# Masked attention between weight tiles: two heads in one step instead of one

### Which function is being tuned?

```python
outs, lses = [], []
for g, (window, dilation) in enumerate(DILATION_GROUPS):
    o_g, lse_g = dilated_window_attention(q_a[:, :, g], k_a[:, :, g], v_a[:, :, g], dilation, window // dilation)
    outs.append(o_g.astype(jnp.float32)); lses.append(lse_g)
mix_w = jax.nn.softmax(jnp.stack(lses, axis=0), axis=0)
o_a = jnp.einsum('gbsh,gbshd->bshd', mix_w, jnp.stack(outs, axis=0))
```

### What was edited?

Attention takes two heads in one step. There are two steps a half, at tiles 65 and 97, instead of four at 65, 84, 97 and 110. The scores of the two heads lie in three banks (those of the first 128 tokens of both heads share S0), the outputs in four, among them the bank TB of the turned chunks, and one group of four transposes turns the outputs. Products, transposes, masks and exponentials are as many as before; the copies of the turned exponentials are one on each of two engines for two heads. Cut:

```diff
-ATT_AT = [65, 84, 97, 110]
+STEP_HEADS = 2
+STEPS = HH // STEP_HEADS
+ATT_AT = [65, 97]
 RET_AT = [123 + 5 * h for h in range(HH)]
 
 EARLY_ROTS = [c for c in ROTS if CHUNKS[c][0] in ("qa", "ka")]
 TURNS = sorted([(READ[c] + 3 + (0 if c in EARLY_ROTS else 3 * t), "chunk", c, t) for c in ROTS for t in range(TOK)]
-               + [(ATT_AT[h] + 13, "head", h, 0) for h in range(HH)])
+               + [(ATT_AT[s] + 13, "head", s, 0) for s in range(STEPS)])
...
+    def scores_at(a, u):
+
+        return (S1 + a, 0) if u else (S0, a * ROW_KEYS[0])
+
+    def output_at(a, u):
+
+        return S1 + a if u else (S0, TB)[a]
...
-        def att_scores(half, h):
+        def att_scores(half, step):
 
             pe.wait_ge(turn_read, half * NT + turn_index("chunk", 2 * NG - 1, 1) + 2)
-            if h:
-                pe.wait_ge(o_norm, half * HH + h)
+            if step:
+                pe.wait_ge(o_norm, half * STEPS + step)
+            elif half:
+                pe.wait_ge(r_read, HH)
+            for a in range(STEP_HEADS):
+                h = step * STEP_HEADS + a
+                for u in range(TOK):
+                    bank, c0 = scores_at(a, u)
+                    pe.matmul(PS[:, bank, c0:c0 + (u + 1) * P], QT[:, 0, h, u * P:(u + 1) * P],
+                              KTT[:, 0, h, 0:(u + 1) * P], start=True, stop=True)
+            for a in range(STEP_HEADS):
+                h = step * STEP_HEADS + a
+                for u in range(TOK):
+                    bank, first = scores_at(a, u)
+                    for g in range(1, NG):
+                        c0 = first + (u + 1) * P + (g - 1) * CM
+                        for c in range(CLASSES):
+                            own = slice(u * P + c * CQ, u * P + (c + 1) * CQ)
+                            mm = pe.matmul(PS[c * CQ:(c + 1) * CQ, bank, c0:c0 + CM], QT[:, g, h, own],
+                                           KTT[:, g, h, c * CM:(c + 1) * CM], start=True, stop=True)
+            mm.then_inc(scored, 1)
+
+        def att_turn(half, step):
+            pe.wait_ge(exped, half * STEPS + step + 1)
             for u in range(TOK):
-                pe.matmul(PS[:, S0 + u, 0:(u + 1) * P], QT[:, 0, h, u * P:(u + 1) * P], KTT[:, 0, h, 0:(u + 1) * P],
-                          start=True, stop=True)
-            for u in range(TOK):
-                for g in range(1, NG):
-                    c0 = (u + 1) * P + (g - 1) * CM
-                    for c in range(CLASSES):
-                        own = slice(u * P + c * CQ, u * P + (c + 1) * CQ)
-                        mm = pe.matmul(PS[c * CQ:(c + 1) * CQ, S0 + u, c0:c0 + CM], QT[:, g, h, own],
-                                       KTT[:, g, h, c * CM:(c + 1) * CM], start=True, stop=True)
-            mm.then_inc(scored, 1)
-
-        def att_turn(half, h):
-            pe.wait_ge(exped, half * HH + h + 1)
-            for u in range(TOK):
-                for col in range(0, ROW_KEYS[u], P):
-                    mm = pe.transpose(PS[:, S0 + u, col:col + P], SM[:, ROW_AT[u] + col:ROW_AT[u] + col + P], ident)
+                for a in range(STEP_HEADS):
+                    bank, c0 = scores_at(a, u)
+                    for col in range(0, ROW_KEYS[u], P):
+                        mm = pe.transpose(PS[:, bank, c0 + col:c0 + col + P],
+                                          SM[:, a, ROW_AT[u] + col:ROW_AT[u] + col + P], ident)
             mm.then_inc(p_turned, 1)
...
+        def att_values(half, step):
+            pe.wait_ge(pt_act, half * STEPS + step + 1)
+            pe.wait_ge(pt_dve, half * STEPS + step + 1)
+            pe.wait_ge(turn_read, half * NT + turn_index("head", step) + 1)
 
             chunk_read(half, 3 * NG - 1)
             pe.wait_ge(v_moved, 16 * V_MOVES * (half + 1))
-            for u in range(TOK):
-                for k in range(u + 1):
-                    c0 = ROW_AT[u] + k * P
-                    pe.matmul(PS[:, S0 + u, 0:P], PT[:, c0:c0 + P],
-                              VA[:, k, h * DH:(h + 1) * DH], start=k == 0, stop=False)
-            for u in range(TOK):
-                for c in range(CLASSES):
-                    c0 = ROW_AT[u] + (u + 1) * P + c * CQ
-                    mm = pe.matmul(PS[c * CQ:(c + 1) * CQ, S0 + u, 0:P], PT[:, c0:c0 + CQ],
-                                   VC[:, c, h * DH:(h + 1) * DH], start=False, stop=True)
+            for a in range(STEP_HEADS):
+                h = step * STEP_HEADS + a
+                for u in range(TOK):
+                    bank = output_at(a, u)
+                    for k in range(u + 1):
+                        c0 = TURNED_AT[u] + a * ROW_KEYS[u] + k * P
+                        pe.matmul(PS[:, bank, 0:P], PT[:, c0:c0 + P],
+                                  VA[:, k, h * DH:(h + 1) * DH], start=k == 0, stop=False)
+            for a in range(STEP_HEADS):
+                h = step * STEP_HEADS + a
+                for u in range(TOK):
+                    bank = output_at(a, u)
+                    for c in range(CLASSES):
+                        c0 = TURNED_AT[u] + a * ROW_KEYS[u] + (u + 1) * P + c * CQ
+                        mm = pe.matmul(PS[c * CQ:(c + 1) * CQ, bank, 0:P], PT[:, c0:c0 + CQ],
+                                       VC[:, c, h * DH:(h + 1) * DH], start=False, stop=True)
             mm.then_inc(o_done, 1)
...
-                pe.wait_ge(o_norm, half * HH + a + 1)
-                for u in range(TOK):
-                    mm = pe.transpose(PS[:, TB, u * P:(u + 1) * P], ON[:, u], ident)
+                pe.wait_ge(o_norm, half * STEPS + a + 1)
+                for b in range(STEP_HEADS):
+                    for u in range(TOK):
+                        c0 = b * SEQ + u * P
+                        mm = pe.transpose(PS[:, TB, c0:c0 + P], ON[:, b, u], ident)
...
+        def att_exp(half, step):
+            act.wait_ge(masked, half * STEPS + step + 1)
+            for a in range(STEP_HEADS):
+                for u in range(TOK):
+                    cols = slice(ROW_AT[u], ROW_AT[u] + ROW_KEYS[u])
+                    last = act.activation(SM[:, a, cols], SM[:, a, cols], ACT.Exp, bias=NM[:, a, u:u + 1],
+                                          accum_out=SUM[:, a, u:u + 1])
             last.then_inc(exped, 1)
...
-        def att_mask(half, h):
-            dve.wait_ge(scored, half * HH + h + 1)
+        def att_mask(half, step):
+            dve.wait_ge(scored, half * STEPS + step + 1)
             dve.wait_ge(m_landed, 16)
             dve.memset(NM[:], 0.0)
-            for u in range(TOK):
-                cols = slice(ROW_AT[u], ROW_AT[u] + ROW_KEYS[u])
-                dve.tensor_tensor_reduce(SM[:, cols], PS[:, S0 + u, 0:ROW_KEYS[u]],
-                                         CST[:, C_MASK + ROW_AT[u]:C_MASK + ROW_AT[u] + ROW_KEYS[u]], DH ** -0.5, -3e38,
-                                         ALU.add, ALU.max, MX[:, u:u + 1])
+            for a in range(STEP_HEADS):
+                for u in range(TOK):
+                    bank, c0 = scores_at(a, u)
+                    cols = slice(ROW_AT[u], ROW_AT[u] + ROW_KEYS[u])
+                    dve.tensor_tensor_reduce(SM[:, a, cols], PS[:, bank, c0:c0 + ROW_KEYS[u]],
+                                             CST[:, C_MASK + ROW_AT[u]:C_MASK + ROW_AT[u] + ROW_KEYS[u]], DH ** -0.5,
+                                             -3e38, ALU.add, ALU.max, MX[:, a, u:u + 1])
...
-            dve.wait_ge(p_turned, half * HH + h + 1)
-            dve.tensor_copy(PT[:, 0:ROW_KEYS[0]], PS[:, S0, 0:ROW_KEYS[0]]).then_inc(pt_dve, 1)
+        def att_pt(half, step):
+            dve.wait_ge(p_turned, half * STEPS + step + 1)
+            dve.tensor_copy(PT[:, 0:TURNED_AT[1]], PS[:, S0, 0:TURNED_AT[1]]).then_inc(pt_dve, 1)
             dve.reciprocal(RS[:], SUM[:])
 
-        def att_norm(half, h):
-            dve.wait_ge(o_done, half * HH + h + 1)
-            for t in range(TOK):
-                last = dve.tensor_scalar(ON[:, t], PS[:, S0 + t, 0:P], RS[:, t:t + 1], None, ALU.mult)
+        def att_norm(half, step):
+            dve.wait_ge(o_done, half * STEPS + step + 1)
+            for a in range(STEP_HEADS):
+                for t in range(TOK):
+                    bank = output_at(a, t)
+                    last = dve.tensor_scalar(ON[:, a, t], PS[:, bank, 0:P], RS[:, a, t:t + 1], None, ALU.mult)
...
```

More of the change, by code:

```diff
@@ L224 @@
 KEYS = sum(ROW_KEYS)
+TURNED_AT = [STEP_HEADS * ROW_AT[t] for t in range(TOK)]
 C_ID = 0
@@ L316, in build @@
     TH = at("TH", 184, [TOK, CH])
-    SM = at("SM", 188, [KEYS])
-    PT = at("PT", 192.5, [KEYS])
+    SM = at("SM", 188, [STEP_HEADS, KEYS])
+    PT = at("PT", 193, [STEP_HEADS * KEYS])
     ST = at("ST", 188, [NG * P])
-    RN = at("RN", 192.5, [TOK, RV])
-    CST = at("CST", 197, [C_END])
-    ON = at("ON", 203.2, [TOK, DH])
+    RN = at("RN", 193.5, [TOK, RV])
+    CST = at("CST", 198, [C_END])
+    ON = at("ON", 202.1, [STEP_HEADS, TOK, DH])
     COS_A = at("COS_A", 204.2, [TOK, 2 * ROT_A])
@@ L326, in build @@
```

(73 more changed lines are left out.)

### What did one profiled run look like?

How to read it: one execution, slowest core, us unless ns; L and a number is a source line. 1 busy time by engine, 2 the same in 40 slices (tenths; PEclk the granted TensorE clock), 3 DMA queues, 4 the chain that set the end, 5 groups by cost and what they waited for, 6 DMA issues and landing times.

```text
span 2049.5 us, 25452 instructions
## 1 busy us (share of the span) xinstructions
PE 1776.7 (87%) x10036; PEld 1146.8 (56%) x10036; DVE 992.4 (48%) x1469; ACT 750.9 (37%) x1321; POOL 15.3 (1%) x34
## 2 busy tenths in 40 slices
PE   9999999999999999999999977766776676667667
PEld 7888888888888888888888432211221122122222
DVE  5454454555444544566564564334433443344357
ACT  5444444344444444354443422222222222122221
POOL 0000000000000000000000000000000000000000
PEclk9999999999999999999999987777777778777788
DMA  7656655455556555467677999999999999999998
GB/s 246 195 175 189 202 175 183 146 185 190 190 182 194 178 185 175 154 193 235 226 280 289 382 432 431 429 432 433 431 431 432 432 432 432 431 431 432 432 425 355
DMA packets 131012, 615.04 MB, mean 300 GB/s; under 512 B 13108, under 2 KB 13780, under 8 KB 116720
## 3 DMA queue, kind: packets, MB, share of 16 engines
q1 hardware_dynamic: 130208, 611.68, 77.4%
q0 software_dynamic: 720, 2.18, 0.6%
HBM read 609.55 MB, written 2.36 MB: 299 GB/s over the span
## 4 chain that ended last, share of the span: by engine, by line
PE 61%; DMA 25%; issue 10%; DVE 2%; DVEq 0%; ACT 0%; POOL 0%; POOLq 0%; SPq 0%
DMA W<-in_w_expert_up_dram 24%; PE PS L605 14%; PE PS L607 14%; PE PS L606 14%; PE PS L1220 11%; PE PS L1197 2%; DMA W<-in_w_expert_down_dram 1%; PE PS L1262 1%; PE PS L1153 1%; PE PS L986 1%; PE PS L1352 0%; PE PS L1333 0%; DVE ZACC L2270 0%; PE PS L1076 0%; PE PS L963 0%
## 5 line engine op out<-in xcount | busy, mean ns | idle before, releaser
L582 DVE TENSOR_TENSOR WL<-RAW,WH 128x1024 fp32r<-128x1024 f32 x384 | 457.4, 1221 | 402.8 <-ACT WH L578 401.2
L578 ACT ACTIVATE WH<-RAW 128x1024 fp32r<-128x1024 f32 x384 | 394.3, 1058 | 257.7 <-PE PS L607 203.8
L605 PE MATMUL PS<-WH,XH 128*128 128x512 f32 x1216 | 479.9, 395 | 0.1
L607 PE MATMUL PS<-WH,XL 128*128 128x512 f32 x1216 | 474.1, 390 | 0.0
L606 PE MATMUL PS<-WL,XH 128*128 128x512 f32 x1216 | 473.3, 389 | 0.0
L1220 PE MATMUL PS<-W,XE 128*32 128x512 f32 x1728 | 246.2, 734 | 116.3 <-DMA W<-in_w_expert_up_dram 116.3
L605 PEld LDWEIGHTS PS<-WH,XH 128*128 128x128 f32 x1216 | 228.3, 188 | 49.8 <-issue 1.9
L607 PEld LDWEIGHTS PS<-WH,XL 128*128 128x128 f32 x1216 | 228.2, 188 | 48.5
L606 PEld LDWEIGHTS PS<-WL,XH 128*128 128x128 f32 x1216 | 228.5, 188 | 45.6
L1220 PEld LDWEIGHTS PS<-W,XE 128*32 128x32 f32 x1728 | 62.2, 132 | 320.5 <-issue 208.0
L2221 DVE TENSOR_TENSOR GSUM_H<-PS,GB 32x512 f32<-32x512 f32 x31 | 21.0, 678 | 365.5 <-ACT UB L1674 365.5
(11 more groups left out here) (333 smaller groups left out, 1516.6 us busy)
## 6 DMA issues: line engine op xcount, KB each, us to landing
RAW<-in_w_in_dram SPq DMA_DIRECT2D x304, 512.0 KB, 4.5
W<-in_w_expert_down_dram SPq DMA_DIRECT2D x28, 4096.0 KB, 28.9
W<-in_w_expert_gate_dram SPq DMA_DIRECT2D x27, 4096.0 KB, 34.8
W<-in_w_expert_up_dram SPq DMA_DIRECT2D x27, 4096.0 KB, 19.8
RAW<-in_w_branch_ret_dram SPq DMA_DIRECT2D x32, 512.0 KB, 5.3
RAW<-in_w_out_dram SPq DMA_DIRECT2D x32, 512.0 KB, 5.4
W<-in_w_expert_down_dram SPq DMA_DIRECT2D x7, 2048.0 KB, 29.2
W<-in_w_expert_gate_dram SPq DMA_DIRECT2D x7, 2048.0 KB, 10.2
```

Of the source, the lines that this page charges most:

```text
L578: act.activation(WH[:, i % RING], RAW[:, i % RING], ACT.Copy).then_inc(hi_done, 1)
L582: dve.tensor_tensor(WL[:, i % RING], RAW[:, i % RING], WH[:, i % RING].bitcast(F32), ALU.subtract).then_inc(lo_done, 1)
L605: pe.matmul(PS[:, bank + t], hs, wh, start=first and j == 0, stop=False)
L607: mm = pe.matmul(PS[:, bank + t], ls, wh, start=False, stop=end)
```

### How long did it take before?

| | |
|---|---|
| time, median of three runs (lowest to highest) | 2053.01 us (2051.06 to 2053.28) |
| profiled execution: its time, its span | 2051.63 us, 2049.5 us |
| busy share of the span: TensorE, VectorE, ScalarE | 87%, 48%, 37% |
| 300 to 400 us (in the projection): TensorE, VectorE, ScalarE busy | 99.94, 49.81, 42.25 of 100 us |
| granted TensorE clock from 0 to 1100 us | 1.00 |
| split of one tile: ScalarE, VectorE (mean) | 1058 ns, 1221 ns |

### Faster or slower?

Change in run time: +0.17%.

Two heads in one step took 2055.86 us (median of 20 runs, 2053.59 to 2059.92) against 2052.51 us for the kernel before (median of 20 runs, 2050.18 to 2054.90): the ratio is 1.0017, with a 95% interval of 1.0011 to 1.0023, so the kernel became slower by about 3.4 us. The two spans are therefore not compared here; the two traces are compared stage by stage.

A forecast was written before the change was run, and what follows sets the result against it. TensorE, which never runs dry in the projection, was taken as the bound: 3.0 us saved at borders and 4.2 us lost waiting for splits give about +1 us, so 2054 us, range 2050.5 to 2058.

The forecast's parts named there:

- Fewer borders on TensorE: Projection, TensorE: fewer switches from dense products to strips and fewer stops save about 0.75 us a pair of heads, 3.0 us for four.
- Longer masks and exponentials: VectorE and ScalarE, each step: masks grow by about 0.85 us and exponentials by 1.1 us, 1.95 us more.
- 1.95 us more against 0.9 us of slack: Split of tile 68, behind the exponentials: TensorE waits about 1.05 us once a step, four times, 4.2 us.
- No other wait in the sum: Projection: the only TensorE wait counted was for the split, 4.2 us; afterwards the splitters catch up.
- Net +1 us, within 0.2%: Whole kernel: 3.0 us saved, 4.2 us lost, about +1 us, no change; chance of staying within 0.2%: 0.82.
- The gain that was named for a kernel without stalls: Whole kernel: if the slack is larger than the one step read shows, no stalls and 2050 us; chance of faster 0.06.

### Why was the forecast right in kind, and what it had wrong in size?

The main cause: **the change slowed the kernel by 3.35 us (2055.86 against 2052.51 us, ratio 1.0017, interval 1.0011 to 1.0023) because TensorE stood still once in each of the four attention steps, waiting for the split of a weight tile that was queued on ScalarE and VectorE behind the masks and exponentials of two heads.** With the masks and exponentials moved one tile later and nothing else, the standstills were gone and the kernel took 2051.27 us. The four standstills cost 5.2 us of the projection: with the products with the values one tile later, which leaves the standstills, it took 891.20 us, and with masks and exponentials one tile later as well, which removes them, 886.00 us (medians of the kernel 2055.51 and 2050.59 us, 4.9 us apart). The gain that the change does bring, 2.8 us, is smaller.

Point by point:

- *Fewer borders on TensorE (fewer stops and fewer changes from dense products to strips), forecast at 3.0 us.* Right: with masks, exponentials and values one tile later, where the profile lists no wait, two heads in a step made the projection 2.84 us shorter than before (886.00 against 888.84 us), and the kernel by 2.0 us in the medians (2050.59 against 2052.59 us, ratio 0.9986, interval 0.9977 to 0.9995). By the starts of the tiles a pair of heads saves 0.28 us at the scores, forecast at 0.33 us, and 0.40 to 0.47 us at the values and the turning together, forecast at 0.45 us, of which 0.15 us had been assumed without a row. The idle 0.33 us where the scores go over from products of 128 rows to strips of 32 occurs eight times in the trace before and four times after. The Trainium skill, TensorEngine Tiling (Array Packing), section Tiling Modes, says that changing the tiling mode drains TensorE. The trace agrees on the way in, with one idle gap of 0.33 us a group, whether the group holds 32 or 64 strip records; on the way back to the dense products the weight loads pause for 0.09 us only.
- *Longer masks and exponentials, forecast at 1.95 us more per step.* Right: from the first mask to the low part of the tile behind (tile 68), before took 198.13 to 201.51 = 3.38 us, after 200.36 to 205.65 = 5.29 us, 1.91 us more. That the split cannot pass them is what the Trainium skill, PSUM — Partial Sum Buffer, section Engine vs sequencer instructions, says of the strict FIFO of ScalarE and VectorE; the trace agrees: the split of tile 68 starts at 204.57 us, right behind the last exponential.
- *1.95 us more against 0.9 us of slack, so a stall of 1.05 us a step, 4.2 us in all.* The mechanism was right, the term too small: 1.3 us a step. The tile started 1.15 us late (3.87 us instead of 2.72 us from tile 67 to 68), because the slack, taken as 0.9 us, was 0.84 us from the end of the low part to the start of the matmul, and 0.06 us of that pass between the two in any case: 1.91 less 0.78 us is 1.13 us. And the tile behind the standstill ran 0.17 us slower (2.89 instead of 2.72 us), which had not been counted.
- *No other wait in the sum.* Wrong, and not seen: at the first step of each half the products with the values waited for value rows that a DMA of GpSimd moves into place, 0.34 and 0.73 us by the profile, and 1.5 us by the starts of the tiles, in the profiled execution of the change. Before, the profile lists no such wait, but there was little room: the longest of these moves took 5.9 us, the last one was issued at 663.5 us, and the products with the values began at 669.55 us, 0.15 us after it landed. In the change the longest took 6.9 us. In an execution with masks and exponentials moved and the values at their old place the longest took 6.1 us, and 0.3 us were lost. Why the move takes longer in the change is not shown: with the values one tile later, standstills and all, the longest took 6.5 us. There the wait was gone, but the median (2055.51 us) lay only 0.35 us below the change, so what the wait costs in an average run is open.
- *Net +1 us, within 0.2%.* The sum of the runs is -2.8 us of borders, +5.2 us of standstills and up to +1.5 us of moved values, +2.4 to +3.9 us; measured +3.35 us, 0.17%. The time stayed within 0.2% (4.1 us) by 0.8 us only, and the interval (up to 1.0023) reaches beyond it, so that part of the forecast held with some luck: the loss came out about three times as large as forecast. The gain that was named for a kernel without stalls, 2050 us, is what it measured with the stalls removed, 2050.59 us. A stretch of 79 weight tiles behind the projection took 225.73 us and 225.75 us before: no part of the loss comes from there.

### What carries over to other kernels?

Merging small steps on the bottleneck engine saves its borders, but it also lengthens the step on the helper engines, and these work in program order. So before merging, read the slack between the helper's next product and its use (here 0.8 us), and compare it with what the merged step adds (here 1.9 us). Where it falls short, move the merged step behind the next due product in the helpers' programs: here one tile took 4.6 us off the time of the merged kernel and so the whole loss. Then read the slack again at the new place: the same move in the kernel with one head in a step left one tile of each half with 0.05 us between its low part and its use, and that kernel gained nothing (2052.79 against 2052.59 us).

### What was not expected of the hardware?

A standstill of TensorE of 0.98 us is followed by twelve matmuls that together take 0.17 us longer (2.89 instead of 2.72 us), at a granted clock of 1.00 throughout this stretch. The first of them lasts 0.50 instead of 0.39 us by the profile, as the first one behind a stop with small products does too.
